# The first two token tiles of a hybrid block's retention pass: half q and k weight sections, one PSUM bank for each turned row block, another order of projections

## The diff under test

The q and the k weights are laid out and loaded as two half sections each (256 columns), so that the first pass has eight sections of q, k, v and g and not six; the semaphore counts move with them. GpSimd issues the two q halves as soon as the first row block has landed, ahead of the statistics of that block; the k halves follow the statistics of the second block, all others those of the fourth. For tiles 0 and 1 each of the four turned blocks gets a PSUM bank of its own, so that a turn no longer waits for the copy before it. In the list, tile 0 is squared, scaled and turned before tile 1 is squared; tile 0's q projections stand ahead of the turns of tile 1; v is done section by section; and the four gate projections of tile 1 move into the fill of tile 0's retention, ahead of its first keys.

```diff
--- before.py
+++ after.py
@@ -21,7 +21,7 @@
     0, 512, 1024, 2048, 3072, 3584, 3712, 3840, 3968, 4096, 4224, 4352, 4376, 5400)
 SEC = {}
 _at = 0
-for _name, _cols in (("q", 512), ("k", 512), ("v0", 512), ("v1", 512), ("g0", 512), ("g1", 512), ("kvA", 512), ("kvB", 280),
+for _name, _cols in (("q0", 256), ("q1", 256), ("k0", 256), ("k1", 256), ("v0", 512), ("v1", 512), ("g0", 512), ("g1", 512), ("kvA", 512), ("kvB", 280),
                      ("ga0", 512), ("ga1", 512), ("nq", 512), ("gb", 1024)):
     SEC[_name] = (_at, _cols)
     _at += 8 * _cols
...
@@ -327,6 +327,8 @@
         gen = banks[0:3]
         pin, po, pk = banks[3], banks[4:6], banks[6]
         wr = self.AR[:].rearrange("p (i k n) -> p i k n", i=6, k=8)
+        wqk = self.AR[:, 0:8192].rearrange("p (i h k n) -> p i h k n", i=2, h=2, k=8)
+        turned = [psb[:]] + [b[:].bitcast(BF16) for b in (po[0], po[1], pk)]
         wkv = [self.KV0[:, 0:4096].rearrange("p (k n) -> p k n", k=8), self.sb("wkvB", [128, 8, 280], BF16)]
         early = [self.KV0[:, 4096 + i * 1024:5120 + i * 1024] for i in range(4)]
         wga = self.WG[:].rearrange("p (h k n) -> p h k n", h=2, k=8)
@@ -373,16 +375,13 @@
             return out
 
 
-        order = [("sq", k // 2, k % 2) for k in range(4)]
-        halves = [project(t) for t in range(2)]
-        for t in range(2):
-            order += [("xn", t, 0), ("xn", t, 1)] + halves[t][0:2]
-        order += [("q", t, hh) for t in range(2) for hh in range(2)]
-        order += [("k", t, hh) for t in range(2) for hh in range(2)]
-        for half in halves:
-            order += half[6:9] + half[11:14]
-        for half in halves:
-            order += half[9:11] + half[14:16]
+        order = [("sq", 0, 0), ("sq", 0, 1), ("xn", 0, 0), ("xn", 0, 1), ("tr", 0, 0), ("tr", 0, 1)]
+        order += [("sq", 1, 0), ("sq", 1, 1), ("xn", 1, 0), ("xn", 1, 1), ("q", 0, 0), ("q", 0, 1), ("tr", 1, 0), ("tr", 1, 1)]
+        order += [("q", 1, 0), ("q", 1, 1), ("k", 0, 0), ("k", 1, 0), ("k", 0, 1), ("k", 1, 1)]
+        order += [("v", 0, 0, 0), ("v", 0, 1, 0), ("zt", 0, 0), ("v", 1, 0, 0), ("zt", 0, 1), ("v", 1, 1, 0)]
+        order += [("v", 0, 0, 1), ("zt", 1, 0), ("v", 0, 1, 1), ("zt", 1, 1), ("v", 1, 0, 1), ("v", 1, 1, 1)]
+        order += [("g", 0, c, half) for half in range(2) for c in range(2)]
+        gates = [("g", 1, c, half) for half in range(2) for c in range(2)]
         for t in range(NTL):
             fill = []
             new = project(t + 1) if 1 <= t < NTL - 1 else []
@@ -406,6 +405,8 @@
             else:
                 fill += ya[0:3] + [("pos", t, 0, 0)] + ya[3:4] + [("pos", t, 0, 1), ("ga", t, 0), ("pos", t, 1, 0), ("ga", t, 1), ("pos", t, 1, 1)]
             fill += [("rot", t, 0), ("ga", t, 2), ("ga", t, 3)]
+            if t == 0:
+                fill = gates + [("key", 0, 0), ("val", 0, 0), ("val", 0, 1), ("key", 0, 1), ("ga", 0, 0), ("rot", 0, 0), ("ga", 0, 1), ("ga", 0, 2), ("ga", 0, 3)]
             core = []
             for c in range(2):
                 core += [("inner", t, c), ("mix", t, c), ("kv", t, c, 0), ("kv", t, c, 1), ("norm", t, c)]
@@ -473,19 +474,21 @@
                     sub = lab[2]
                     k = 2 * t + sub
                     pe.wait_ge(s_xn, k + 1)
-                    tr_bank(lab)
+                    if t >= 2:
+                        tr_bank(lab)
+                    dst = turned[k if t < 2 else 0]
                     for kc in range(8):
-                        ins = eng.transpose(out=psb[:, kc * 128:(kc + 1) * 128], in_=xn[k % 2][:, kc * 128:(kc + 1) * 128], identity=ident[:])
+                        ins = eng.transpose(out=dst[:, kc * 128:(kc + 1) * 128], in_=xn[k % 2][:, kc * 128:(kc + 1) * 128], identity=ident[:])
                     ins.then_inc(s_tr, 1)
                 elif kind in ("q", "k"):
                     hh = lab[2]
                     bank = gen_bank(lab)
                     h_ready(t)
-                    self.landed(pe, 1 if kind == "q" else 2)
+                    self.landed(pe, (1 if kind == "q" else 3) + hh)
                     for dh in range(2):
-                        sec, col = (0 if kind == "q" else 1), (2 * hh + dh) * 128
+                        sec, col = (0 if kind == "q" else 1), dh * 128
                         for kc in range(8):
-                            ins = eng.matmul(bank[:, dh * TT:(dh + 1) * TT], lhsT=wr[:, sec, kc, col:col + 128], rhs=hTs[b][:, kc, :], start=(kc == 0), stop=(kc == 7))
+                            ins = eng.matmul(bank[:, dh * TT:(dh + 1) * TT], lhsT=wqk[:, sec, hh, kc, col:col + 128], rhs=hTs[b][:, kc, :], start=(kc == 0), stop=(kc == 7))
                     ins.then_inc(s_gen, 1)
                 elif kind in ("v", "g"):
                     c, half = lab[2], lab[3]
@@ -493,7 +496,7 @@
                     cs = slice(c * 128, (c + 1) * 128)
                     bank = gen_bank(lab)
                     h_ready(t)
-                    self.landed(pe, (3 if kind == "v" else 5) + half)
+                    self.landed(pe, (5 if kind == "v" else 7) + half)
                     for kc in range(8):
                         ins = eng.matmul(bank[:, :], lhsT=hTs[b][:, kc, cs], rhs=wr[:, sec, kc, :], start=(kc == 0), stop=(kc == 7))
                     ins.then_inc(s_gen, 1)
...
@@ -522,7 +525,8 @@
                 elif kind == "key":
                     dd = lab[2]
                     bank = gen_bank(lab)
-                    self.landed(pe, 8)
+                    h_ready(t)
+                    self.landed(pe, 10)
                     for dc in range(2):
                         part, col = divmod(((0, 128), (256, 512))[dd][dc], 512)
                         for kc in range(8):
...
@@ -623,7 +627,8 @@
                     if t >= 2:
                         act.wait_ge(s_gen, gi[("ga", t - 2, 3)])
                         act.wait_ge(s_h[b], 16 * (t // 2))
-                    eng.copy(out=hTs[b][:, :, sub * 128:(sub + 1) * 128], in_=psb[:].rearrange("p (k j) -> p k j", k=8)).then_inc(s_ta, 1)
+                    src = turned[2 * t + sub if t < 2 else 0]
+                    eng.copy(out=hTs[b][:, :, sub * 128:(sub + 1) * 128], in_=src.rearrange("p (k j) -> p k j", k=8)).then_inc(s_ta, 1)
                 elif kind == "q":
                     hh = lab[2]
                     act.wait_ge(s_po, 2 * (t - 1))
@@ -802,7 +807,11 @@
                 return self.w_in[:, at:at + 8 * cols]
 
             us = self.wup_scr.rearrange("f p n -> (f p) n")
-            names = ("q", "k", "v0", "v1", "g0", "g1")
+            names = ("q0", "q1", "k0", "k1", "v0", "v1", "g0", "g1")
+            homes = [self.AR[:, i * 2048:(i + 1) * 2048] for i in range(4)] + [self.AR[:, i * 4096:(i + 1) * 4096] for i in range(2, 6)]
+            pool.wait_ge(s_x[0], 16)
+            for i in range(2):
+                self.load(pool, i, homes[i], section(names[i]))
             for lab in order:
                 kind, t = lab[0], lab[1]
                 if kind == "sq":
@@ -810,25 +819,26 @@
                     pool.wait_ge(s_sq, k + 1)
                     pool.settle(eng.tensor_scalar(out=ss[k % 4][:], in0=ss[k % 4][:], scalar1=EPS, scalar2=None, op0=ALU.add))
                     eng.tensor_tensor(out=ss[k % 4][:], in0=ss[k % 4][:], in1=mhalf[:, 0:1], op=ALU.pow).then_inc(s_rs, 1)
-                    if k in (0, 3):
-                        pool.wait_ge(s_x[k], 16)
-                        for i in (range(0, 2) if k == 0 else range(2, 6)):
-                            self.load(pool, i, self.AR[:, i * 4096:(i + 1) * 4096], section(names[i]))
+                    if k == 1:
+                        for i in range(2, 4):
+                            self.load(pool, i, homes[i], section(names[i]))
                     if k == 3:
+                        for i in range(4, 8):
+                            self.load(pool, i, homes[i], section(names[i]))
                         for i, name in enumerate(("kvA", "kvB")):
-                            self.load(pool, 6 + i, wkv[i][:].rearrange("p k n -> p (k n)"), section(name))
+                            self.load(pool, 8 + i, wkv[i][:].rearrange("p k n -> p (k n)"), section(name))
                         for i in range(2):
-                            self.load(pool, 8 + i, wga[:, i, :, :].rearrange("p k n -> p (k n)"), section(("ga0", "ga1")[i]))
+                            self.load(pool, 10 + i, wga[:, i, :, :].rearrange("p k n -> p (k n)"), section(("ga0", "ga1")[i]))
                         for i in range(2):
-                            self.load(pool, 10 + i, wro[:, i, :, :].rearrange("p k n -> p (k n)"), self.w_ret_o[:, i * 4096:(i + 1) * 4096])
+                            self.load(pool, 12 + i, wro[:, i, :, :].rearrange("p k n -> p (k n)"), self.w_ret_o[:, i * 4096:(i + 1) * 4096])
 
                     if 2 <= t < 10:
                         kc, h = t - 2, lab[2]
                         rows = slice((2 * kc + h) * 176, (2 * kc + h + 1) * 176)
```

(12 more changed lines are left out.)

## What the kernel has to compute

```python
h   = rmsnorm(x, norm_mix)
P   = h @ w_in      # retention q, k, v, gate; attention q, keys, values; merge gates
y_a = retention(q, k, v, g, gn_g) @ w_ret_o
y_b = nsa(...) @ w_nsa_o
x   = x + (sigmoid(ga) * y_a + sigmoid(gb) * y_b) @ w_out
x   = x + conv_ffn(rmsnorm(x, norm_ffn), w_up, conv_w, conv_b, w_down)
out = rmsnorm(x, norm_final)
```

## Baseline

| what | before |
|---|---|
| median of 3 runs | 2560.09 us (2430.14 to 2812.82) |
| profiled execution, its own time | 2435.5 us |
| its span, slowest core (core 1) | 2434.0 us |
| spans of the other seven cores | 2420.5 to 2423.8 us |
| TensorE busy, of the span | 2361.7 us (97%) |
| VectorE / ScalarE / GpSimd busy | 1383.2 / 1326.8 / 369.3 us |
| DMA, mean over the span | 88 GB/s |
| DMA, first 120 us of core 1 | 177 GB/s |

### Its profile

How to read it: one execution, slowest core, us unless ns; L and a number is a source line. 1 busy time by engine, 2 the same in 40 slices (tenths; PEclk the granted TensorE clock), 3 DMA queues, 4 the chain that set the end, 5 groups by cost and what they waited for, 6 DMA issues and landing times. The chain is left out here.

```text
span 2434.0 us, 60868 instructions; the slowest of 8 cores (2420.5 to 2434.0 us)
## 1 busy us (share of the span) xinstructions
PE 2361.7 (97%) x20984; PEld 1741.1 (72%) x20984; DVE 1383.2 (57%) x3109; ACT 1326.8 (55%) x3151; POOL 369.3 (15%) x537
## 2 busy tenths in 40 slices
PE   6799999999999899999999999999999999999998
PEld 4577877777878566666666666777777777777776
DVE  2445545545544566676676664666666665555565
ACT  3445545545543677777777774444444444444444
POOL 1111211211101132222223332000000000000000
PEclk9899999999999999999999999999999999999999
DMA  9943553545329423223222226611111111111110
GB/s 184 172 110 80 105 127 78 105 109 94 88 73 218 123 63 100 86 80 109 68 71 81 63 88 210 186 56 45 45 45 45 49 49 45 44 45 45 44 45 36
DMA packets 189851, 213.38 MB, mean 88 GB/s; under 512 B 113968, under 2 KB 159152, under 8 KB 185552
## 3 DMA queue, kind: packets, MB, share of 16 engines
q1 hardware_dynamic: 185872, 171.63, 24.0%
q0 software_dynamic: 3680, 37.87, 10.1%
HBM read 182.28 MB, written 82.35 MB: 109 GB/s over the span
## 5 line engine op out<-in xcount | busy, mean ns | idle before, releaser
L1569 ACT ACTIVATE s_pe<-psf 128x512 bf16<-128x512 f32 x824 | 444.0, 601 | 126.3 <-PE psf L1476 83.7
L1927 PE MATMUL psf<-s_wdn,s_uT 128*128 128x512 bf16 x1408 | 306.5, 379 | 0.0
L1949 ACT COPY psf<-s_halo 128x2 f32<-128x2 f32 x308 | 50.2, 163 | 375.7 <-PE psf L1915 372.9
L1927 PEld LDWEIGHTS psf<-s_wdn,s_uT 128*128 128x128 bf16 x1408 | 137.7, 98 | 162.7
L1996 DVE SCALAR_TENSOR_TENSOR s_t<-psf,s_cw,s_t 128x256 f32<-128x256 f32 x352 | 169.6, 482 | 87.7 <-ACT s_t L1952 84.5
L1959 ACT ACTIVATE s_ge<-s_t,s_cb 128x256 f32<-128x256 f32 x352 | 178.7, 508 | 54.9 <-DVE s_t L1997 53.6
L1997 DVE SCALAR_TENSOR_TENSOR s_t<-psf,s_cw,s_t 128x256 f32<-128x256 f32 x352 | 170.3, 484 | 37.9 <-DVE s_t L1996 1.4
L1952 ACT ACTIVATE s_t<-psf,s_cw 128x256 f32<-128x256 f32 x352 | 169.0, 480 | 0.5
L1491 PEld LDWEIGHTS bank<-s_VS,s_pe 128*128 128x128 bf16 x2176 | 123.0, 97 | 60.5 <-issue 4.8
L1720 POOL TENSOR_TENSOR s_ONS<-s_ONS,s_ft 128x256 f32<-128x256 f32 x128 | 96.5, 754 | 386.0 <-DVE s_ft L1677 386.0
L2004 DVE TENSOR_TENSOR s_uT<-s_ge,psf 128x256 bf16<-128x256 f32 x352 | 144.7, 411 | 7.9 <-ACT s_ge L1959 7.1
(11 more groups left out here) (296 smaller groups left out, 4880.9 us busy)
## 6 DMA issues: line engine op xcount, KB each, us to landing
s_xt<-x SPq DMA_DIRECT2D x32, 512.0 KB, 3.4
x_scr<-s_xt SPq DMA_DIRECT2D x32, 512.0 KB, 4.5
wup_scr<-w_up POOLq DMA_DIRECT2D x16, 704.0 KB, 12.2
s_X<-x SPq DMA_DIRECT2D x16, 512.0 KB, 15.5
s_late<-x SPq DMA_DIRECT2D x16, 512.0 KB, 15.9
ma_scr<-s_maT SPq DMA_DIRECT2D x16, 512.0 KB, 9.8
s_maTN<-ma_scr SPq DMA_DIRECT2D x32, 256.0 KB, 4.2
s_WO<-x_scr SPq DMA_DIRECT2D x16, 512.0 KB, 5.2
```

The source lines that it names most:

```text
L1569: eng.activation(out=pe_[(p - 1) % 7][:], in_=scb[(p - 1) % 3][:, :], func=AF.Exp, scale=0.125).then_inc(s_exp, 1)
L1927: ins = eng.matmul(pd[:, :], lhsT=uT[:, fc, sub * 128:(sub + 1) * 128], rhs=wdn[:, fc, half * 512:(half + 1) * 512], start=(fc == 0), stop ...
```

## Measured

Change in run time: +0.31%.

Over 22 runs each, the changed kernel has a median of 2438.11 us and the kernel before one of 2434.03 us. The ratio after to before is 1.0031, with a 95% interval of [1.0018, 1.0044]: the change makes the kernel slower, by 0.3%. (In some runs of either kernel the cores of a die show a lower granted clock and the time is longer, as in two of the three runs above; the ratio leaves these out, the medians don't, and without them they are 2425.86 us before and 2437.89 after.) In the 14 runs of the kernel before that are left, eleven take 2423 to 2431 us and three 2437 to 2441 us; of the 20 of the changed kernel 19 take 2435 to 2440 us. So the size of the loss depends on how the two groups of before are averaged: 0.3% by the ratio, 0.5% by these medians. Its sign doesn't.

What follows compares the result with a forecast made beforehand. Bound by TensorE, busy 97% of the span; of its 2 to 4 us lead, 2 to 3 us remain after the DMA, near 2,419 us on ordinary cores; with core 1's possible wait, likeliest 2,428 us, range 2412 to 2446 us.

Steps and rivals of the forecast that it cites:

- TensorE begins sooner: At the front, first q projections run at 17 to 18 us, third projection begins near 23.5 us; TensorE 2 to 4 us ahead.
- The merge gates' weights land about 1 us sooner: At the merge gates, weights landing at 77.00 us come perhaps 1 us earlier, using DMA time left free in the first 10 us.
- 2 to 3 us remain on an ordinary core: After most of TensorE's lead meets the DMA, 2 to 3 us are left, for a span near 2,419 us.
- the third projection's start: At the front, ScalarE squares tile 1 behind tile 0's copies, so the third projection begins near 23.5 us.
- The wait for the store is of the crowded queue; the change neither removes nor shortens it: Core 1's 12.06 us wait for a copy held up by the turned rows' store stays, and may or may not appear again.
- Tile 1's gates trigger the store later, so more cores meet the wait, 2,444 us: Next rows and store triggered later, behind the first retention steps; more cores meet the store's wait, some 10 us longer: 2,444 us.

## Review

### Why the prediction was wrong

**The main cause.** The change lets tile 2's statistics come sooner, and three weight copies from HBM to HBM hang on them (2.1 MB written): the first starts at 91.24 to 95.24 us on the eight cores, where it started at 92.65 to 97.19. Where it starts before about 93 us, the copies take the DMA engines before a store of tile 0's turned rows is through, and ScalarE then waits some 20 us for that store, TensorE 16 to 17 us. The kernel ends with its slowest core, so one caught core decides. The store lands at 116.4 and 117.7 us on the two caught cores, and at 115.4 us on the one caught core of before; so a caught core only waits longer for being ahead, and in the profiled executions ends at 2433.3 to 2434.0 us with the change or without. Starting only those three copies sooner in the kernel before caught all eight cores and gave 2438.46 us, the changed kernel's 2438.11. Holding only them back in the changed kernel left no late core and gave 2419.43 us.

**"TensorE begins sooner": right, its second half too early.** The prediction had the first projections at 17 to 18 us. They start at 16.61 to 17.87 us on the eight cores, but tile 1's at 25.0 to 26.9 us, some 2 us later than the forecast 23.5. The forecast read one core, whose first projection started at 22.33 us before; on the seven others it was 23.27 to 27.17 us.

**"The merge gates' weights land about 1 us sooner": wrong.** The prediction took the idle DMA time of the first 10 us as room. The change didn't fill it (busy share 0.67 to 0.76 on the eight cores, 0.66 to 0.76 before), and the wait for these weights, where there is one, ends at 79.25 to 80.12 us against 77.00 to 78.34 before. That the gates' weights bound this place was right; with tile 1's gates put back TensorE waited 5.57 to 7.31 us there. What the prediction left out is that the reordered list has waits of its own ahead of the gates: on all eight cores TensorE waits 1.9 us for ScalarE and 2.4 us for VectorE between 70 and 78 us, where it waited 0.32 us before.

**"2 to 3 us remain on an ordinary core": about right in size.** With the three copies held back to 123 to 128 us in both kernels, the change is worth 2.5 to 2.9 us. In the profiled executions the ordinary cores ended at 2414.1 to 2417.2 us, against 2420.5 to 2423.8 us, some 5 us. That the size came out is in part luck, since two of the terms behind it, the third projection's start and the weights' landing, were off by some 2 to 3 us.

**"The wait for the store is of the crowded queue; the change neither removes nor shortens it": the step that failed.** The prediction saw the wait on the one late core of before, 12.06 us of TensorE, and took it for something that may or may not appear and that the change leaves alone. So it forecast 2,428 us, faster than before, where the kernel became slower. It never asked what crowded the queue. The trace of before had the answer: the late core was also the one whose weight copies started first, at 92.65 us, where the seven others started at 93.73 to 97.19 us. The change shifts that moment. A core of the changed kernel that didn't wait for the merge gates' weights started its copies at 91.24 us and lost 16.31 us of TensorE; one that waited 1.24 us for them, and ran at a granted clock of 0.86 of full speed from 80 to 90 us instead of 1.00, started them at 94.24 us and was spared. So the two cores that were soonest through the merge gates became the slowest. Over the executions that the ratio rests on, 90 of 160 core spans were above 2,428 us, and the time settled near 2,438 us.

**"Tile 1's gates trigger the store later, so more cores meet the wait, 2,444 us", the prediction's way to a slower kernel: the right wait, for the wrong reason.** More cores do meet it, but the store is issued sooner, not later: SyncE's row loads ahead of it start at 65.8 to 67.0 us where they started at 67.9 to 71.9. What reaches it is the copies, which come sooner too.

**What stays open.** The start of the copies doesn't decide alone: one core started them at 94.98 us and still waited 6.95 us on ScalarE. On which cores the gates' weights land in time isn't explained. Whether the store is slowed by the turns that the queues take or also by the order in which completions land wasn't separated.

### What to carry to other kernels

Before a stage is sped up, list the transfers that its events start, and see what is still in the DMA engines at the moment to which they would move. A wait that only one core shows is a margin that is nearly used up: look for what that core did first, not for chance. Bulk transfers that nobody needs for long deserve a start of their own, tied to a point where the queues are empty; here moving three of them turned 0.3% slower into 0.2% faster.

### What the runs showed of the hardware

While HBM-to-HBM copies with packets of 16 KB ran on one queue, the other queue, with packets under 0.5 KB, got 1.9% of the DMA engines' time (102 to 112 us on the late core), though both had work and sent 64 and 89 packets. On an early core it was 2.1% in the same stretch, but its store had landed before. The same store of 512 KB landed 26.8 to 28.7 us after its issue with the copies held back, 32.9 us on an early core of the changed kernel, 48.1 us on a late one, and 45.6 to 49.5 us on all cores when the copies started sooner.

A short wait can cost more than its length: after 1.24 us of waiting for the merge gates' weights, the same group of 16 matmuls took 3.49 us, against 1.91 us on a core without the wait, with the granted clock at 0.86 against 1.00 of full speed in the mean of 80 to 90 us (0.5 being the lower of its two levels, 1.2 GHz). It need not: in the kernel before a core waited 2.00 us there and its group took 1.91 us. And it isn't the only way to the lower clock: a core of the changed kernel that didn't wait for these weights had fallen to 0.67 in the mean of 76 to 80 us, after waits of 1.88 and 2.43 us for ScalarE and VectorE, and its group took 2.60 us; another core had waits of 1.91 and 2.43 us and stayed at 1.00.
